# Sums of squares of two norms, and three modulation operations, on GpSimd

**Profiler page.** One profiled execution on the slowest core, in us unless ns is written; L12 is line 12 of the kernel. 1 busy time (PEld: TensorE's weight loads), 2 busy tenths in 40 slices (PEclk: granted clock), 3 DMA queues, 4 the chain that ended last, 5 costly groups with the idle time before them and its releaser, 6 DMA issues.

```text
span 1286.1 us, 21748 instructions; the slowest of 8 cores (1282.2 to 1286.1 us)
## 1 busy us (share of the span) xinstructions
PE 1234.1 (96%) x7424; PEld 668.8 (52%) x7520; DVE 768.0 (60%) x1478; ACT 587.2 (46%) x1092; POOL 136.1 (11%) x168
## 2 busy tenths in 40 slices
PE   2899999999999999999999999999999999999996
PEld 0445565555555555545454555554555555554544
DVE  3487875545445454568777768754545445454577
ACT  3368543333333333367535666433333333333476
POOL 2100000000000000045221230000000000000041
PEclk9899999999999999999999999999999999999998
DMA  9999576435252433311100045430303031100015
GB/s 205 214 218 170 90 119 105 95 60 97 51 99 49 83 67 66 67 33 34 33 2 1 1 70 95 99 56 11 67 1 67 1 67 33 34 1 1 1 73 207
DMA packets 20954, 91.34 MB, mean 71 GB/s; under 512 B 2752, under 2 KB 7152, under 8 KB 12768
## 3 DMA queue, kind: packets, MB, share of 16 engines
q0 software_dynamic: 11664, 76.52, 31.9%
q1 hardware_dynamic: 9184, 13.43, 3.6%
HBM read 145.95 MB, written 11.01 MB: 122 GB/s over the span
## 4 chain that ended last, share of the span: by engine, by line
PE 90%; DVE 3%; issue 2%; DMA 2%; ACT 1%; POOL 1%; DVEq 0%; ACTq 0%; POOLq 0%
PE ps L1066 36%; PE ps L1040 35%; PE ps L1313 5%; PE ps L1226 4%; PE ps L1196 4%; DMA ring<-w_pack 2%; PE ps L876 2%; PE ps L598 1%; PE ps L655 1%; PE ps L787 1%; DVE xT_sb L767 1%; DVE hT_sb L720 1%; PE ps L1228 1%; ACT sq L652 1%; PE ps L1279 1%
## 5 line engine op out<-in xcount | busy, mean ns | idle before, releaser
L767 DVE SCALAR_TENSOR_TENSOR xT_sb<-ps,modT,xT_sb 128x384 f32<-128x384 f32 (+3 forms) x728 | 458.2, 637 | 426.9 <-PE ps L1066 381.5
L1066 PE MATMUL ps<-arena,ring 128*128 128x384 bf16 (+3 forms) x2605 | 518.3, 342 | 3.5 <-DVE xT_sb L767 2.1
L1040 PE MATMUL ps<-hT_sb,ring 128*128 128x384 bf16 (+2 forms) x2539 | 514.7, 344 | 4.3 <-DVE modT L606 0.7
L1046 ACT ACTIVATE arena<-ps 128x384 bf16<-128x384 f32 (+3 forms) x324 | 169.9, 527 | 489.3 <-PE ps L1040 489.3
L1066 PEld LDWEIGHTS ps<-arena,ring 128*128 128x128 bf16 x2624 | 253.7, 98 | 218.2 <-issue 3.4
L1040 PEld LDWEIGHTS ps<-hT_sb,ring 128*128 128x128 bf16 x2592 | 250.9, 98 | 218.8 <-issue 3.1
L1048 ACT ACTIVATE arena<-arena 128x384 bf16<-128x384 bf16 (+3 forms) x324 | 180.7, 560 | 27.1
L573 POOL DMA_DIRECT2D ring<-w_pack x62 | 33.3, 539 | 848.6 <-PE ps L598 335.6
L647 POOL TENSOR_TENSOR sq<-sq 128x384 f32<-128x384 f32 (+3 forms) x70 | 79.9, 1141 | 177.0 <-ACT sq L643 172.1
L652 ACT ACTIVATE sq<-xT_sb 128x384 bf16<-128x384 f32 (+3 forms) x136 | 62.9, 507 | 24.8 <-DVE xT_sb L767 17.9
L643 ACT ACTIVATE sq<-xT_sb 128x384 f32<-128x384 f32 (+1 forms) x80 | 45.3, 574 | 44.7 <-DVE xT_sb L767 28.9
(11 more groups left out here) (106 smaller groups left out, 553.5 us busy)
## 6 DMA issues: line engine op xcount, KB each, us to landing
ring<-w_pack POOLq DMA_DIRECT2D x62, 1024.0 KB, 8.7
xT_sb<-x_pack POOLq DMA_DIRECT2D x3, 1536.0 KB, 38.0
xT_sb<-x_pack POOLq DMA_DIRECT2D x2, 2048.0 KB, 34.7
y_pack<-xT_sb SPq DMA_DIRECT2D x8, 512.0 KB, 3.1
y_pack<-xT_sb SPq DMA_DIRECT2D x8, 384.0 KB, 2.5
ring<-w_pool POOLq DMA_DIRECT2D x1, 1024.0 KB, 32.4
y_pack<-xT_sb SPq DMA_DIRECT2D x4, 256.0 KB, 2.5
arena<-sp_pack POOLq DMA_DIRECT2D x1, 736.0 KB, 15.8
```

The source lines that it names most:

```text
L767: nodes.append(S.op("dve", lambda e: e.scalar_tensor_tensor(out=xs, in0=P_(v)[:, 0:n], scalar=mcol(l, vG, dco), in1=xs, op0=ALU.mult, op1= ...
L1040: mms = [(lambda e, dc=dc: e.matmul(P_(v)[:, 0:n], pv(key, 512)[:, dc, fc * 128:(fc + 1) * 128], hT.ap()[:, dc, c0:c0 + n], start=(dc == 0 ...
L1046: ev = S.op("act", lambda e: e.activation(out=av, in_=P_(v)[:, 0:n], func=AF.Relu), reads=[(v.key, 0, 1)], writes=ak, cost=c_act(n), vbs=[v])
L1066: mms.append((lambda e, fc=fc, av=av: e.matmul(P_(v)[:, 0:w], pv(key, 1024)[:, fc, dco * 128:(dco + 1) * 128], av, start=(fc == 0), stop=( ...
```

**Old kernel.**

| what | value |
|---|---|
| time, median of 3 runs | 1288.41 us (1287.64 to 1290.18) |
| profiled execution: its own time, span of its slowest core | 1287.61 us, 1286.1 us |
| TensorE busy | 1234.1 us (96%) |
| VectorE busy | 768.0 us (60%) |
| ScalarE busy | 587.2 us (46%) |
| GpSimd busy | 136.1 us (11%) |
| chain that ended last, by engine | PE 90%, DVE 3%, issue 2%, DMA 2% |

**Computes.**

```python
def rms_norm(x, g):
    xf = x.astype(jnp.float32)
    y = xf * lax.rsqrt(jnp.mean(xf * xf, axis=-1, keepdims=True) + EPS)
    return (y * g.astype(jnp.float32)).astype(x.dtype)

def modulate(x, g, shift, scale):
    return rms_norm(x, g) * (1 + scale) + shift

def trunk(...):
    for i in range(DEPTH):
        sh1, sc1, g1, sh2, sc2, g2 = ada_modulation(c, w_ada[i], b_ada[i])
        h = modulate(x, norm_g[i, 0], sh1, sc1)
        ...                          # mixer: pooling (layer 0) or spatial gating (layer 1)
        x = x + g1 * y
        h = modulate(x, norm_g[i, 1], sh2, sc2)
        x = x + g2 * channel_mlp(h, mlp_w1[i], mlp_w2[i])
    return rms_norm(x, final_g), ...
```

**Change tried.** The second norm of layer 0 takes the `summed` form for the fourth and the fifth group: seven additions of squares on GpSimd and one matmul with ones in place of eight matmuls; with it the inverse root stays in the PSUM bank. The three operations that normalise and modulate the sample's input of the pooling mixer go from VectorE to GpSimd. The scheduler gets GpSimd's modelled cost for them.

```diff
     def h2_prompt(g, base):
         t0, n = GP[g]
         S.base = base
-        R, RK = stats(t0, n)
+        R, RK = stats(t0, n, summed=g in (3, 4))
         z_ops(hb(g), t0, n, R, RK)
         affine(0, 1, hb(g), n, "mix")
...
-        S.op("dve", lambda e: e.tensor_tensor(out=h32, in0=xT.ap()[:, :, TP:T], in1=rb(Fixed(R1s.ap()), 8), op=ALU.mult),
-             reads=XK(TP, T) + [("R1s", 0, 1)], writes=hk, cost=c_tt(1024))
-        S.op("dve", lambda e: e.tensor_tensor(out=h4, in0=h4, in1=mod_bc(0, 1, 0, 8), op=ALU.mult), reads=hk + [MK(0, 1)], writes=hk, cost=c_tt(1024))
-        S.op("dve", lambda e: e.tensor_tensor(out=h4, in0=h4, in1=mod_bc(0, 0, 0, 8), op=ALU.add), reads=hk + [MK(0, 0)], writes=hk, cost=c_tt(1024))
+        S.op("pool", lambda e: e.tensor_tensor(out=h32, in0=xT.ap()[:, :, TP:T], in1=rb(Fixed(R1s.ap()), 8), op=ALU.mult),
+             reads=XK(TP, T) + [("R1s", 0, 1)], writes=hk, cost=c_pool(1024))
+        S.op("pool", lambda e: e.tensor_tensor(out=h4, in0=h4, in1=mod_bc(0, 1, 0, 8), op=ALU.mult), reads=hk + [MK(0, 1)], writes=hk, cost=c_pool(1024))
+        S.op("pool", lambda e: e.tensor_tensor(out=h4, in0=h4, in1=mod_bc(0, 0, 0, 8), op=ALU.add), reads=hk + [MK(0, 0)], writes=hk, cost=c_pool(1024))
         S.op("dve", lambda e: e.tensor_copy(out=H4[:, :, :, 15:23], in_=h4), reads=hk, writes=Hk, cost=c_tt(1024))
```

**Estimate beforehand.** The prediction took TensorE to bound the kernel where the change acts: 1288.4 - 1.9 (saved matmuls) = 1286.5 us, and 1286.2 us with a little of the gaps behind VectorE closing. The range was 1283.0 to 1289.8 us.

**Outcome.** Change in run time: +0.19%.

The kernel with the change takes 1291.12 us against 1288.7 us (medians of 20 runs each); the ratio is 1.0019, with a 95% interval of 1.0012 to 1.0026. It is slower by about 2.4 us. The forecast was 1286.2 us. The medians are of all runs, but every ratio and interval, in the experiments too, leaves out those in which the cores of a die ran at a lower clock, so a ratio can differ a little from the quotient of two medians.

What follows compares the result with a forecast made beforehand.

Steps and rivals of the forecast that it cites:

- The forecast gain: Whole kernel: from 1288.4 to 1286.5 us by 1.9 us of saved matmuls, 1286.2 us if gaps behind VectorE close a little.
- 7/8 of the norms' matmuls, 1.9 us: Two norms on TensorE: one of eight ones-matmuls is left of each, so 7/8 of 2.17 us goes, 1.9 us.
- should keep it from holding up TensorE: Stretch that VectorE fills: the first two moved operations, about 1.2 us each, free VectorE; no gain or loss counted there.
- the longer chain of the norms: Fourth group's norm comes 3 to 5 us later, but its first MLP matmul starts about 18 us after the old norm matmuls.
- a modulation operation takes about 3 us on GpSimd: Sample's third moved operation: about 3 us, scaled from the 384-column addition; its chain grows by nearly 2 us, filled by other matmuls.
- The way to the other side: GpSimd's waiting operations hold back a weight load, TensorE stands some 5 us, 1291.5 us; slower by over 0.2% had chance 0.15.

**Why the prediction was wrong.**

The main cause: the two halves of the change, woven together, give GpSimd a run of five operations without a gap (122.63 to 129.75 us), and a VectorE instruction with two SBUF inputs could not proceed until that run paused. The fifth group's first pooling sum took 7.38 us instead of 0.71, the residual additions behind it came late, and TensorE stood for 5.04 us and then worked at a granted clock of 0.50, the lower level of 1.2 GHz, in 130 to 135 us (0.50 to 0.77 on the eight cores). With one wait that lets VectorE's pooling sums go first, all else and every order unchanged, the kernel took 1283.02 us beside 1286.91 us of the kernel before: a ratio of 0.9973, against 1.0019 without the wait. So the block costs some 5.9 us (4.4 to 7.5 us by the two intervals), and the rest of the change wins about 3.5 us. Five additions on GpSimd that nobody needs, put beside the same pooling sum in the kernel before, cost 0.44% by themselves.

The forecast gain was there once the block was gone, and by its middle value larger than forecast (2.2 to 4.8 us by the interval). With the wait, TensorE stood for 0.66 us from 115 to 190 us, against 1.88 us in the kernel before (medians of the eight cores); these 1.2 us and the 1.9 us of the saved matmuls make 3.1 us, an estimate beside the 3.5 us.

The Trainium skill states the rule in "SBUF — State Buffer", section "Who interferes with whom": a VectorE instruction with two SBUF inputs contends with a GpSimd instruction that reads SBUF. By the same page's section "Summary: rules for kernel authors" the one that is second to issue is blocked until the first has finished. The trace agrees as far as it goes (7.38 us against 0.71), and residual additions with one input in PSUM were not touched: six of them took 3.23 us beside a GpSimd addition, and 3.23 us before. But where the skill's summary section has the wait end with the first operation, the trace shows it lasting through four further ones that followed without a gap, 6.1 us more. Nor did being first help: with the five unneeded additions the pooling sum's record begins 0.36 us before theirs on four cores, and it still ended 0.6 us behind the last of them. The measurement decides.

Point by point:

- That 7/8 of the norms' matmuls, 1.9 us, would go: right in TensorE's work, but not by itself a gain. With the additions of squares on GpSimd alone the kernel took 1288.07 us, 0.12% slower than the kernel before: VectorE is full in this stretch, and TensorE stood 1.91 us and 0.69 us for it. By the program the longer of these waits is for the PSUM bank in which this form keeps the inverse root until VectorE has read it, a term that the prediction does not have.
- That moving the sample's operations off VectorE "should keep it from holding up TensorE": this step failed. It counted the time that the operations free on VectorE (2 x 1.2 us) and took GpSimd's time to be free in turn. In the changed kernel's order they lie between the additions of squares and fill the gaps in which VectorE would have got through. With these operations alone moved the pooling sums lost 0.3 to 0.9 us each, TensorE still stood 1.4 to 1.6 us for VectorE's residual additions from 115 to 190 us, against 1.6 to 1.8 us in the kernel before, and the kernel took 1285.51 us, not to be told from the kernel before.
- That the longer chain of the norms stays hidden: right in effect, wrong in size. The fourth group's norm matmul came not 3 to 5 us but some 18 us later (144.33 us; the old eight ended at 126.51), because TensorE, standing still, held up what GpSimd waits for; with the one wait put in it came at 136.29 us, some 10 us after the old eight, and TensorE waited 0.64 us for it.
- That a modulation operation takes about 3 us on GpSimd: too much. It took 2.35, 1.95 and 1.96 us. The 1.14 us for an addition that it was scaled from is a mean over four shapes; those of 384 columns alone took 1.00 us. The sample's last one ran at 152.98 us in the changed kernel, against 164.15 us on VectorE before, since the scheduler had also moved the matmuls ahead of it; that chain got no longer.
- The way to the other side that was named, held-back weight loads and 1291.5 us, gave nearly the measured time by another mechanism. On none of the eight cores of the changed kernel did TensorE wait for a load after 115 us.

How the 5.9 us split between standing and clock is only an account. On the profiled core, the slowest, TensorE's 3.99 us at 0.50 and 4.95 us at 0.84 are 2.0 and 0.8 us of lost work beside the 5.04 us, 7.8 us in all; whether some of that was won back later or the 5.9 us are too low was not traced.

**What to carry to other kernels.**

Work moved from VectorE to GpSimd is not off VectorE's back: as long as GpSimd runs without a gap, VectorE's instructions with two SBUF inputs may stand still, and all that is queued behind them with them. Two moves that do little harm one by one can close each other's gaps, so look at the merged order of GpSimd's queue beside VectorE's, and let short VectorE work on the path go first with a wait on GpSimd's side. A form that saves matmuls but keeps its result in a PSUM bank also keeps that bank from TensorE until the last reader is done. And a matmul saved in a stretch where another engine is full is worth nothing until that engine gets room too.

**What the runs showed of the hardware that was not expected.**

- A VectorE operation of 0.71 us took 7.38 us beside an unbroken run of GpSimd operations of about 1 to 2.4 us each, and 4.90 us beside five of together 3.95 us: it got its turn not between two of them, but at the run's first pause. A pause of 0.20 us was enough (1.27 us beside additions with such pauses).
- The profile counts such a wait as busy time: VectorE showed 5.00 of 5 us with one instruction. In the chain of waits it appears as 6.82 us of "issue", with no releaser named.
- Five GpSimd additions without any consumer near made the whole kernel 0.44% slower, more than the change itself.
